# The low part of a weight piece written by one VectorE operation instead of two, in a two-layer decoder trunk

## The edit

The four half buffers of `whi` become halves of two full ones, and so do those of `wlo`. VectorE waits until both halves of a piece's high part are there and writes the low part of the whole piece in one subtraction, which then raises `lo_done` by 2. Short pieces (n below 1024 per half) are taken as two runs of n columns at a stride. ScalarE's copies, TensorE's waits and the DMA issues are written as before.

```diff
-        whi = [place(f"whi{i}", [P, HALF], F32R) for i in range(4)]
-        wlo = [place(f"wlo{i}", [P, HALF], F32R) for i in range(4)]
+        whi2 = [place(f"whi{i}", [P, PIECE], F32R) for i in range(2)]
+        wlo2 = [place(f"wlo{i}", [P, PIECE], F32R) for i in range(2)]
+        whi = [whi2[i // 2][:, HALF * (i % 2):HALF * (i % 2 + 1)] for i in range(4)]
+        wlo = [wlo2[i // 2][:, HALF * (i % 2):HALF * (i % 2 + 1)] for i in range(4)]
...
         def split_lo(eng, pc, n=HALF):

-            for hf in range(2):
-                eng.wait_ge(hi_done, 2 * pc.number + hf + 1)
-                q = pc.part(hf)
-                nc.vector.tensor_tensor(wlo[q][:, 0:n], pc.raw[:, hf * n:(hf + 1) * n],
-                                        whi[q][:, 0:n].bitcast(F32), ALU.subtract).then_inc(lo_done, 1)
+            eng.wait_ge(hi_done, 2 * pc.number + 2)
+            q = pc.first % 2
+            lo = wlo2[q][:, :].rearrange("p (h n) -> p h n", h=2)[:, :, 0:n]
+            hi = whi2[q][:, :].rearrange("p (h n) -> p h n", h=2)[:, :, 0:n]
+            raw = pc.raw[:, 0:2 * n].rearrange("p (h n) -> p h n", h=2)
+            nc.vector.tensor_tensor(lo, raw, hi.bitcast(F32), ALU.subtract).then_inc(lo_done, 2)
```

## What the kernel has to compute

```python
for l in range(DEPTH):                       # DEPTH = 2
    h = rmsnorm(x, attn_norm[l])
    x = x + hybrid_mixer(h, ...)             # h @ w_in, four branches, w_branch, w_out
    h = rmsnorm(x, ffn_norm[l])
    if l % 2 == 0:
        x = x + (silu(h @ w_gate) * (h @ w_up)) @ w_down      # width 2816
    else:
        x = x + moe_swiglu(h, ...)           # 8 experts of width 1408, top 2
```

## Where the time went without the edit

| | before |
|---|---|
| time, median of 3 runs | 1221.35 us (1220.91 to 1221.81) |
| span of the profiled execution, from its first to its last instruction | 1218.0 us |
| TensorE busy with matmuls | 1102.8 us (91%) |
| VectorE busy | 895.5 us (74%), of it 547.4 us in the subtractions of line 296 |
| ScalarE busy | 665.4 us (55%), of it 469.9 us in the copies of line 289 |
| DMA | 248.68 MB, mean 204 GB/s |
| chain that ended last, by engine | PE 61%, DVE 23%, ACT 8%, issue 5%, DMA 2% |

### Its profile

How to read it: one execution, slowest core, us unless ns; L and a number is a source line. 1 busy time by engine, 2 the same in 40 slices (tenths; PEclk the granted TensorE clock), 3 DMA queues, 4 the chain that set the end, 5 groups by cost and what they waited for, 6 DMA issues and landing times.

```text
span 1218.0 us, 17931 instructions
## 1 busy us (share of the span) xinstructions
PE 1102.8 (91%) x6592; PEld 960.5 (79%) x6592; DVE 895.5 (74%) x1298; ACT 665.4 (55%) x915; POOL 28.4 (2%) x76
## 2 busy tenths in 40 slices
PE   5989999698999998979999678999999999999997
PEld 4667787588999996767787558889898888889886
DVE  3567897864555556477897755879898888989896
ACT  4536647244334435436547243667676676766673
POOL 5000000030000000000000000000000000000000
PEclk9989999799999999989999787999999999999998
DMA  9634454364555554434454183888989898999982
GB/s 238 203 104 138 139 164 149 137 174 157 185 184 167 180 195 150 158 104 138 136 176 152 55 276 98 260 294 270 325 282 321 283 323 286 313 292 303 299 278 83
DMA packets 174574, 248.68 MB, mean 204 GB/s; under 512 B 7056, under 2 KB 127954, under 8 KB 174528
## 3 DMA queue, kind: packets, MB, share of 16 engines
q1 hardware_dynamic: 172384, 243.02, 60.7%
q0 software_dynamic: 2144, 5.03, 1.9%
HBM read 246.99 MB, written 1.05 MB: 204 GB/s over the span
## 4 chain that ended last, share of the span: by engine, by line
PE 61%; DVE 23%; ACT 8%; issue 5%; DMA 2%; DVEq 0%; ACTq 0%; SPq 0%
PE bank L308 18%; PE bank L310 17%; PE bank L309 17%; DVE wlo L296 9%; ACT whi L289 4%; DMA ring<-in_w_in 2%; PE bank L866 1%; DVE x L1802 1%; PE bank L865 1%; DVE gates L1536 1%; DVE h L1537 1%; ACT h L1011 1%; DVE h L1281 1%; PE bank L886 1%; PE bank L887 1%
## 5 line engine op out<-in xcount | busy, mean ns | idle before, releaser
L296 DVE TENSOR_TENSOR wlo<-ring,whi 128x1024 fp32r<-128x1024 f32 (+2 forms) x486 | 547.4, 1163 | 167.5 <-ACT whi L289 164.7
L289 ACT CAST whi<-ring 128x1024 fp32r<-128x1024 f32 (+2 forms) x486 | 469.9, 1002 | 212.4 <-PE bank L310 199.4
L308 PE MATMUL bank<-whi,hTh 128*128 128x512 f32 (+2 forms) x832 | 293.3, 353 | 13.0 <-DVE hTl L1260 6.6
L309 PE MATMUL bank<-wlo,hTh 128*128 128x512 f32 (+2 forms) x832 | 287.4, 345 | 0.0
L310 PE MATMUL bank<-whi,hTl 128*128 128x512 f32 (+2 forms) x832 | 287.1, 345 | 0.0
L308 PE MATMUL bank<-whi,xgh 128*128 128x256 f32 x704 | 204.6, 291 | 14.7 <-DVE wlo L296 13.3
L309 PE MATMUL bank<-wlo,xgh 128*128 128x256 f32 x704 | 199.3, 283 | 0.0
L310 PE MATMUL bank<-whi,xgl 128*128 128x256 f32 x704 | 199.2, 283 | 0.0
L308 PEld LDWEIGHTS bank<-whi,hTh 128*128 128x128 f32 x832 | 161.3, 194 | 33.9 <-DVE hTl L1260 7.8
L310 PEld LDWEIGHTS bank<-whi,hTl 128*128 128x128 f32 x832 | 161.0, 194 | 18.8
L309 PEld LDWEIGHTS bank<-wlo,hTh 128*128 128x128 f32 x832 | 161.4, 194 | 17.9 <-issue 0.5
(11 more groups left out here) (312 smaller groups left out, 1068.4 us busy)
## 6 DMA issues: line engine op xcount, KB each, us to landing
ring<-in_w_in SPq DMA_DIRECT2D x48, 1024.0 KB, 5.1
ring<-in_moe_w_gate SPq DMA_DIRECT2D x40, 1024.0 KB, 5.6
ring<-in_moe_w_up SPq DMA_DIRECT2D x40, 1024.0 KB, 6.0
ring<-in_moe_w_down SPq DMA_DIRECT2D x40, 1024.0 KB, 5.5
ring<-in_ffn_w_gate SPq DMA_DIRECT2D x11, 1024.0 KB, 5.3
ring<-in_ffn_w_up SPq DMA_DIRECT2D x11, 1024.0 KB, 5.4
ring<-in_ffn_w_down SPq DMA_DIRECT2D x11, 1024.0 KB, 4.9
ring<-in_w_branch SPq DMA_DIRECT2D x8, 1024.0 KB, 5.4
```

The source lines that it names most:

```text
L289: nc.scalar.copy(whi[pc.part(hf)][:, 0:n], pc.raw[:, hf * n:(hf + 1) * n]).then_inc(hi_done, 1)
L296: nc.vector.tensor_tensor(wlo[q][:, 0:n], pc.raw[:, hf * n:(hf + 1) * n], whi[q][:, 0:n].bitcast(F32), ALU.subtract).then_inc(lo_done, 1)
L308: nc.tensor.matmul(o, sh, wh, start=start, stop=False)
L309: nc.tensor.matmul(o, sh, wl, start=False, stop=False)
```

## Expected

From 730 us to the end TensorE was taken to set the pace, VectorE close behind (busy 454 and 412 of 488 us). Sum: 1221 + 48 (expert delays) - 3 (VectorE's saving) = 1266 us, range 1240 to 1292.

## Timing with the edit

The kernel now needs 8.9% more time.

The kernel became slower: 1331.19 us (1329.76 to 1332.61, 4 runs) against 1221.58 us, a ratio of 1.0894 with an interval of 1.0874 to 1.0914. The profiled execution has a span of 1328.0 us against 1218.0.

A forecast was written before the change was run, and what follows sets the result against it.

The forecast's parts named there:

- What the merged operation saves: All 243 pieces: under 0.1 us each on VectorE; 3 us taken off, only where TensorE already waits for low parts.
- The delay of TensorE after an up piece: Expert stage, step shown: TensorE begins the next gate piece 1.9 us late, waiting for the merged subtraction.
- In the mixers and the dense feed-forward ... I count nothing net: Mixers and dense feed-forward: a piece occupies TensorE twice as long, so no net loss was counted.
- About 4.5 us ... about 1.5 us more; eight passes make 48 us: Experts: three late steps a pass about 4.5 us, paired pieces and turn about 1.5 more; 48 us over eight passes.
- the paired pieces and the turn to the next pass: Expert stage: the paired pieces and the turn between passes together lose about 1.5 us a pass.
- The rival that VectorE's freed time decides (1212 us): Delays overlap with TensorE's present waits and VectorE's freed time decides: about 1212 us; chance of faster 0.07.

## Looking back

### Why the prediction had the direction right and the size wrong

The kernel lost 110 us; 45 were forecast (1266 us, at most 1292). The main cause of the loss is that the merged subtraction can begin only when ScalarE has made the second of two copies, and hands over both halves only at its end. With the waits and the hand-over of the change but the old two operations the kernel took 1329.10 us against 1331.19 for the change and 1220.95 for the kernel before. The length of the operation and its buffers have no part in it that was measured: with the buffers alone it took 1221.01 us.

**What the merged operation saves: right that it is little.** In the trace it takes 2.29 us, where two in a row took 2.36. VectorE's busy time fell by 14.9 us. The forecast took off 3 us for it; no gain shows in the time, since the kernel with both delays and the old two operations took 1329.10 us (1326.63 to 1333.61) against 1331.19 (1329.76 to 1332.61). The Trainium skill, "VectorE: DVE Perf Modes", section on the TRN2 errata, gives 2,291 ns for a float32 tensor_tensor add of 2,048 columns; the subtraction here agrees (mean 2,291 ns for that form). The Trainium skill, "Vector Engine (DVE) Microarchitecture Reference", section 5.2, gives about 75 ns for each instruction after overlap, from integer streams; the 0.07 us per piece here agree.

**The delay of TensorE after an up piece: right for the step shown.** The forecast followed one step of the expert stage through sigmoid, two copies, subtraction and gate piece and came to 1.9 us. In the same step TensorE's interval between the two piece starts grew from 2.94 to 4.80 us, by 1.86.

**"In the mixers and the dense feed-forward ... I count nothing net": this is the step that failed outright, by 32 us.** The reason given was only that a piece keeps TensorE busy twice as long there. TensorE's direct waits for the low part did grow little, by 4.3 us, but that was not all. VectorE takes its work in a fixed order, and the attention's softmax stands behind a split (the subtraction that makes a piece's low part). Before, half the subtraction was done while the second copy was still awaited, and the softmax began 2.22 us after that copy's start; now 3.35 us. At one pair of splits in the first mixer TensorE's wait for the softmax grew from 1.54 to 3.63 us. With the matmuls of the two traces paired in order, waits that grew make 22.5 of the 32 us: 8.3 for the softmax, 4.3 for the low part itself, 4.3 for normalised activations, 3.3 for the rotated queries and keys, the rest smaller; the other 9.9 lie between matmuls without a wait. With VectorE made to wait for both copies, but two operations and a separate hand-over of each half, the stages ahead of the experts lost 29.5 us of the 32.2; with only the hand-over late they lost 5.8, of which 2.9 is no more than the scatter between traces.

**"About 4.5 us ... about 1.5 us more; eight passes make 48 us" in the experts: mis-sized, 78 us measured.** The forecast priced, one by one, the gate pieces whose copies stand behind an up piece's sigmoid (4.5 us a pass) and the paired pieces and the turn to the next pass (1.5 us), and nothing else. In the same pairing, from start to start and over all eight passes, the gate pieces cost 22.5 us where 36 were put down, and the turns with the paired pieces 14.0 where 12 were. So the terms that were counted come to 36.5 us and not 48; that the forecast of 48 came as near to 78 as it did is in part luck. What was not counted makes the rest: 18.5 us at the starts of other pieces, 7.9 at waits for VectorE's additions to x behind a split, and 14.6 between matmuls without a wait. The two delays together cost more than their sum: with two operations of 1,024 columns the experts lost 30.4 us when VectorE waited for both copies, 28.6 when only the hand-over was late, and 77.6 with both. Alone, each is partly taken up by time that the low part had in hand at a place; together they go beyond it at further places. In one pass the start of one up piece, two down pieces and the last up piece made TensorE wait 0.2 to 0.7 us with both delays, and not at all, or 0.1 us, with either alone. At the turn to the next pass the wait grew by 2.1 us, where 1.5 had been put down for it and the paired pieces together, and a wait for VectorE's additions behind a split grew by 1.1 us, which had not been counted. Of the 18.6 us by which both exceed the sum, about 12 lie at such waits and about 7 between matmuls without one.

**A slower TensorE, not in the forecast.** Of the 6,592 pairs of matmuls, those that wait in one trace or the other hold 85.5 of the 110 us, and 24.5 (9.9 ahead of the experts, 14.6 in them) lie between matmuls without a wait. The mean granted clock fell from 0.95 to 0.93 ahead of the experts and from 0.98 to 0.97 in them. How much of the 24.5 us the clock makes was not measured. That the longer waits brought it down fits the rows at the end of this document, but was not tested by itself.

**The rival that VectorE's freed time decides (1212 us)**, with the delays hidden in waits that were there anyway, needed VectorE to be what the experts wait for because it is busy. VectorE was 85% busy there before (406.76 of the 475.60 us from the first expert matmul on) and is 72% busy now; its idle time ahead of the subtraction rose from 164.7 to 316.5 us in the whole kernel. It was waited for because it was late, not because it was full. The Trainium skill, "Perfetto Trace Analysis", section "Optimizing Scalar/DVE Operations", says that larger operations can help if the engine is saturated, and that where it is not, but other engines wait for it, smaller ones may let work finish sooner. The kernels here agree with the second half: at equal work, starting and releasing by halves is worth 108 us (1329.10 against 1221.01).

### What to carry to other kernels

When two operations of a pipeline are made one, price three things beside the saved start: the merged one starts at its last input, it releases at its own end, and everything behind it in its engine's order moves with it. The last is easy to miss, because it shows up as other lines' waits (here a softmax) in stages where the data itself is in time. Delays that come singly may be taken up by slack (time that a result has in hand before it is needed); add them together before deciding that each is small.

### What the runs showed of the hardware that was not expected

After the longest wait in the experts, the one at the turn to the next pass, TensorE ran at the lower of its clocks for a while. At one such turn in the kernel after (length, busy time with the number of instructions on TensorE's matmuls, its weight loads, VectorE, ScalarE and GpSimd, granted clock, DMA share and GB/s):

```profile
975.50:980.30 4.80, 1.29 (x6) 0.71 (x4) 2.99 (x3) 4.80 (x7) 0.00 (x0) 1.00 0.62 198
980.30:984.40 4.10, 4.05 (x21) 4.06 (x22) 3.51 (x3) 1.70 (x3) 0.00 (x0) 0.58 0.69 215
984.40:988.00 3.60, 3.60 (x31) 3.55 (x31) 1.84 (x1) 1.20 (x2) 0.00 (x0) 1.00 0.89 338
```

TensorE was busy for 1.29 of 4.80 us, then worked without a pause at a granted clock of 0.58 on average, so mostly at 1.2 GHz, with 21 matmuls in 4.10 us, and then at full clock with 31 in 3.60. At the same turn in the kernel before the full clock was granted throughout, with TensorE busy for 1.92 of the 3.40 us ahead and 35 matmuls in the next 4.10:

```profile
917.50:920.90 3.40, 1.92 (x11) 1.30 (x10) 2.01 (x3) 2.93 (x4) 0.00 (x0) 1.00 1.02 385
920.90:925.00 4.10, 4.10 (x35) 4.10 (x36) 4.10 (x5) 4.10 (x6) 0.00 (x0) 1.00 0.94 277
```

The fall to the lower clock came behind all seven turns of the kernel after (waits of 3.5 to 4.1 us). In the kernel before it came behind the first alone (a wait of 1.99 us) and behind none of the other six (1.46 to 1.51 us).
